# A block mask added to attention scores on TensorE instead of masked query copies, and a first tile that begins with its values

**Profile.** One profiled execution on the slowest core, in us unless ns is written; L12 is line 12 of the kernel. 1 busy time (PEld: TensorE's weight loads), 2 busy tenths in 40 slices (PEclk: granted clock), 3 DMA queues, 4 the chain that ended last, 5 costly groups with the idle time before them and its releaser, 6 DMA issues.

```text
span 850.0 us, 21022 instructions; the slowest of 8 cores (844.2 to 850.0 us)
## 1 busy us (share of the span) xinstructions
PE 765.1 (90%) x7056; PEld 416.9 (49%) x7056; DVE 614.9 (72%) x1350; ACT 597.4 (70%) x789; POOL 269.9 (32%) x255
## 2 busy tenths in 40 slices
PE   0238999999999999999999999899999999999985
PEld 0214444454555555655555554445555555654542
DVE  1125588878878878787767787788878878788643
ACT  2003757766867787888999776668777778889970
POOL 7017316323550343211024227514641144201110
PEclk9999999999999999999999999999999999999997
DMA  8999905341103103132100323232202102020203
GB/s 156 198 224 168 211 8 83 68 149 53 73 27 124 27 12 115 41 111 77 51 26 20 113 78 90 76 100 77 74 26 76 51 27 76 2 101 2 100 26 125
DMA packets 24522, 68.95 MB, mean 81 GB/s; under 512 B 2145, under 2 KB 8417, under 8 KB 24418
## 3 DMA queue, kind: packets, MB, share of 16 engines
q1 hardware_dynamic: 14546, 52.14, 18.7%
q0 software_dynamic: 9872, 15.47, 12.2%
HBM read 66.28 MB, written 16.78 MB: 98 GB/s over the span
## 4 chain that ended last, share of the span: by engine, by line
PE 78%; ACT 5%; DVE 5%; DMA 4%; issue 4%; POOL 2%; another core or an unknown queue 1%; DVEq 0%; ACTq 0%; SPq 0%; POOLq 0%
PE W L376 23%; PE W L522 13%; PE W L385 12%; PE OB L502 8%; PE S L480 7%; DMA KV<-w_ada 3%; PE W L404 3%; ACT PT L612 2%; PE W L451 2%; PE W L396 2%; PE W L368 2%; PE W L409 2%; PE W L425 1%; POOL PT L911 1%; DMA PT<-x 1%
## 5 line engine op out<-in xcount | busy, mean ns | idle before, releaser
L376 PE MATMUL W<-HT,WI 128*128 128x512 bf16 x1024 | 242.3, 382 | 10.8 <-DMA WI<-w_in 8.2
L612 ACT ACTIVATE PT<-S 128x1024 bf16<-128x1024 f32 x224 | 222.6, 1022 | 25.4 <-PE OB L502 13.0
L911 POOL TENSOR_TENSOR PT<-PT,CB 128x512 bf16<-128x512 bf16 x64 | 79.2, 1238 | 297.5 <-ACT PT L608 297.3
L376 PEld LDWEIGHTS W<-HT,WI 128*128 128x128 bf16 x1024 | 95.0, 98 | 117.7 <-issue 20.0
L899 POOL TENSOR_TENSOR RSC<-SM 128x8 bf16<-128x8 f32 x64 | 109.6, 1712 | 124.2 <-DVE SM L678 124.0
L385 PE MATMUL W<-WI,HT 128*128 128x512 bf16 x512 | 120.1, 379 | 0.0
L502 PE MATMUL OB<-KV,PT 128*128 128x65 bf16 x2176 | 109.7, 194 | 7.9 <-POOL PT L911 3.7
L502 PEld LDWEIGHTS OB<-KV,PT 128*128 128x128 bf16 x2176 | 88.8, 97 | 49.3 <-issue 30.0
L545 ACT ACTIVATE SQ<-W 128x512 bf16<-128x512 f32 x64 | 38.1, 596 | 62.9 <-PE W L376 54.9
L385 PEld LDWEIGHTS W<-WI,HT 128*128 128x128 bf16 x512 | 47.3, 97 | 51.0 <-issue 1.7
L522 PE MATMUL W<-WO,YL 128*128 128x512 bf16 x256 | 67.1, 385 | 1.7 <-ACT YA L599 1.3
(11 more groups left out here) (128 smaller groups left out, 1283.1 us busy)
## 6 DMA issues: line engine op xcount, KB each, us to landing
X<-x SPq DMA_DIRECT2D x63, 512.0 KB, 4.2
out<-X SPq DMA_DIRECT2D x32, 512.0 KB, 2.6
WI<-w_in POOLq DMA_DIRECT2D x6, 1024.0 KB, 61.7
KV<-w_ada POOLq DMA_DIRECT2D x8, 512.0 KB, 20.8
WO<-w_ada POOLq DMA_DIRECT2D x8, 256.0 KB, 87.4
WO<-w_out POOLq DMA_DIRECT2D x1, 2048.0 KB, 18.3
QP<-con SPq DMA_DIRECT2D x1, 573.0 KB, 12.0
DW<-dwc POOLq DMA_DIRECT2D x1, 512.0 KB, 67.3
```

The lines of the kernel that those rows point to most:

```text
L376: o = e.matmul(wb(st)[:, :], WI[:, kt, ft * 128:(ft + 1) * 128], HT[:, kt, :], start=(kt == 0), stop=(kt == 7))
L612: e.activation(PT[:, g % 2, :], S[g % 2][:, :], AF.Exp).then_inc(a_ex.sem, a_ex.tick(g))
L911: e.tensor_tensor(p, p, bcast(TRI, [[0, 2], [0, 2], [1, 128]]), ALU.mult).then_inc(g_tri.sem, g_tri.tick(H))
```

**Timings so far.**

| | before |
|---|---|
| time, median of 3 runs | 852.07 us (850.83 to 852.16) |
| time of the profiled execution | 851.57 us |
| its span, slowest core (core 6) | 850.0 us |
| spans of the 8 cores | 844.2 to 850.0 us |
| mean granted TensorE clock, by core | 0.992 to 0.998 |
| TensorE busy | 765.1 us, 90% |
| VectorE, ScalarE, GpSimd busy | 614.9, 597.4, 269.9 us |
| TensorE busy in 0 to 64 us, of 64 | 13.9 us |
| TensorE busy in 64 to 106 us, of 42 | 38.8 us |
| TensorE busy in 212 to 425 us, of 213 | 208.3 us |
| TensorE busy in 637 to 808 us, of 171 | 165.3 us |
| TensorE busy in 830 to 850 us, of 20 | 11.3 us |
| the multiplication into QP, VectorE, 96 steps | 59.6 us |

**Computes.**

```python
D_MODEL = 1024; BATCH = 16; SEQ = 2048; N_HEADS = 8; HEAD_DIM = 64
MOBA_BLOCK = 256; MOBA_TOPK = 3

def hybrid_layer(x, c, w_ada, b_ada, norm_g, w_in, ...):
    shift, scale, gate = jnp.split(jax.nn.silu(c) @ w_ada + b_ada, 3, axis=-1)
    h = rms_norm(x, norm_g) * (1.0 + scale[:, None, :]) + shift[:, None, :]
    xl, gl, q, k, v, ga = jnp.split(h @ w_in, cuts, axis=-1)
    y_lru = rg_lru(causal_depthwise_conv(xl, conv_w, conv_b), ...) * jax.nn.silu(gl)
    q = rms_norm(q.reshape(B, S, N_HEADS, HEAD_DIM), q_norm_g)
    k = rms_norm(k.reshape(B, S, N_HEADS, HEAD_DIM), k_norm_g)
    y_att = moba_attention(q, k, v).reshape(B, S, D_ATTN) * jax.nn.silu(ga)
    return x + gate[:, None, :] * (jnp.concatenate([y_lru, y_att], axis=-1) @ w_out)

# moba_attention, per head and query:
    gate = q . mean(k of block n) for past blocks n
    selected = top 3 of gate over the past blocks
    p = softmax over the keys of the selected blocks and of the own block (causal)
    out = p @ v
```

**Patch.** For a masked group, two more products follow the score products and are added to the same PSUM tile: the stationary operand is one column of the identity, repeated 128 times, which picks the row of the transposed mask that belongs to the pair of heads and the block; the moving operand is that mask row for 256 queries, read twice (512 columns). The mask holds 0 for a chosen block and -1e30 for another, so that the exponential is 0. The steps `es`, `nvs` and `cr`, the copies `QP` and `NVS`, and the constants for them (a second load of 573 KB, `CST2`) are gone, and the mask of a query block is transposed in one step `mt` instead of two. In the first tile the value weights come in 8 parts (`ld_v`), up to three value steps go through these parts together, and the value steps stand ahead of the keys in the new order. All four tiles of x of the first tile are loaded at once, the reloads of x and of the gate bias later. The order strings of all engines are new; the new TensorE order begins `bbabbddcchchihccihh` where the old one began `bbabbcchhcichdich` (`b` is `tr`, `a` is `ada`, `c` is `zk` or `zq`, `d` is `zv`, `h` is `ss`, `i` is `bc`).

```diff
--- before.py
+++ after.py
@@ -18,7 +18,7 @@
 EPS = 1e-6
 NEG = -1.0e30
-C_IDENT, C_TRI, C_IND2, C_ESEL, C_ONES4, C_NBM, NCON = 0, 128, 256, 258, 1154, 1274, 1404
+C_IDENT, C_TRI, C_IND2, NCON = 0, 128, 256, 258
 P_CT, P_BADA, P_NORMG, P_CONVB, P_LBA, P_LBI, P_LAM, P_GQ, P_GK, NPAR = 0, 16, 32, 40, 44, 48, 52, 56, 57, 58
@@ -87,67 +77,62 @@
 G0 = first_groups()
 PE_ORDER = (
...
 ACT_ORDER = (
...
 DVE_ORDER = (
...
 POOL_ORDER = (
...
 def rows():
     q_ = [(n, q) for n in range(NT) for q in (4, 5, 6, 7, 0, 1, 2, 3)]
     us = [(n, u) for n in range(NT) for u in range(4)]
-    late = [H for H in range(64) if (H // 4) % 8 >= 4]
     def row(kind, at=us):
         return [(kind, n, i) for n, i in at]
     ada, gate = [("ada", 0, 0)], [("gate", 0, x) for x in range(4)]
     zqk = [("zk" if q >= 4 else "zq", n, q % 4) for n, q in q_]
     ss, bc = row("ss", q_), row("bc", q_)
-    nvs = [("nvs", n, h) for n in range(NT) if n % 4 >= 2 for h in range(2)]
     sel = [("sel", 0, B) for B in range(16) if B % 8 >= 4]
-    mt = [("mt", 0, P) for P in range(32) if (P // 2) % 8 >= 4]
-    es = [("es", H, i0) for H in late for i0 in range(0, (H // 4) % 8, 2)]
+    mt = [("mt", 0, B) for B in range(16) if B % 8 >= 4]
     qk = [("qk", H, g) for H in range(64) for g in range(G0[H], G0[H + 1])]
     yt = [("yt", 0, B) for B in range(16)]
     ou = [("ou", B, x) for B in range(16) for x in range(4)]
-    pe = [ada, row("tr"), zqk, row("zv"), row("zg"), row("zx"), row("zl"), ss, bc, row("cv"), row("gr"), row("gi"), nvs, sel,
-          mt, es, [("cr", 0, H) for H in late], qk, [("pv", H, g) for k, H, g in qk], yt, ou, gate]
+    pe = [ada, row("tr"), zqk, row("zv"), row("zg"), row("zx"), row("zl"), ss, bc, row("cv"), row("gr"), row("gi"), sel,
+          mt, qk, [("pv", H, g) for k, H, g in qk], yt, ou, gate]
     act = [row("xl"), zqk, row("zv"), row("zg"), row("zx"), row("zl"), row("cv"), row("gr"), row("gi"), row("gx"),
            [("sq", n, p) for n in range(NT) for p in range(2)], mt, yt, qk]
     dve = [ada, row("xl"), row("xn"), row("tr"), zqk, ss, bc, [("km", n, i) for n, i in q_ if i >= 4], row("zx"), row("zl"),
-           row("zg"), row("cv"), row("gi"), row("s1"), row("s2"), row("s3"), nvs, sel, es,
+           row("zg"), row("cv"), row("gi"), row("s1"), row("s2"), row("s3"), sel,
            [("fin", 0, H) for H in range(64)], ou, gate]
-    pool = [row("xl"), ss, row("rx", q_), [("tri", H, G0[H + 1] - 1) for H in range(64)], [("ones", 0, 0), ("cb2", 0, 0), ("wo", 0, 0)]]
+    pool = [row("xl"), ss, row("rx", q_), [("tri", H, G0[H + 1] - 1) for H in range(64)], [("ones", 0, 0), ("wo", 0, 0)]]
     return pe, act, dve, pool
@@ -234,8 +218,6 @@
     WADA = KV[:, 0:16384].rearrange("p (k n) -> p k n", k=8)
     WADG = WO
     CST = OT[:, 0:258]
-    CST2 = QP[:].rearrange("p a i n -> p (a i n)").bitcast(F32)[:, 0:NCON - 258]
-    G1 = QP[:].rearrange("p a i n -> p (a i n)").bitcast(F32)[:, 0:1024]
     X3 = PT[:].rearrange("p a n -> p (a n)").bitcast(F32)
     def xslot(n, u):
@@ -303,6 +286,14 @@
         tfree[st] = wnum[held[-3]] if len(held) >= 3 else "none"
         held.append(rel)
+
+    v_follow = {}
+    for a, b in zip(pe_plan, pe_plan[1:]):
+        if a[0:2] == ("zv", 0) and b[0:2] == ("zv", 0):
+            v_follow[b] = v_follow.get(a, a)
+            if list(v_follow.values()).count(v_follow[b]) > 2:
+                del v_follow[b]
+
     def wn(*st):
         return wnum.get(st, "none")
@@ -376,11 +367,27 @@
                     o = e.matmul(wb(st)[:, :], WI[:, kt, ft * 128:(ft + 1) * 128], HT[:, kt, :],
                                  start=(kt == 0), stop=(kt == 7))
                 o.then_inc(p_w.sem, p_w.tick(wnum[st]))
+            elif k == "zv" and n == 0 and st in v_follow:
+                pass
+            elif k == "zv" and n == 0:
+                run = [st] + [t for t in v_follow if v_follow[t] == st]
+                for t in run:
+                    gw(w, t)
+                    w.wait_ge(d_w, wn("tr", 0, t[2] // 2 * 2))
+                    w.wait_ge(d_w, wn("tr", 0, t[2] // 2 * 2 + 1))
+                for kt in range(8):
+                    w.wait_ge(ld_v[kt], 0)
+                    for t in run:
+                        o = e.matmul(wb(t)[:, :], HT[:, kt, t[2] * 128:(t[2] + 1) * 128], WI[:, kt, 2048:2560],
+                                     start=(kt == 0), stop=(kt == 7))
+                        if kt == 7:
+                            o.then_inc(p_w.sem, p_w.tick(wnum[t]))
             elif k in ("zv", "zg"):
                 c = 4 if k == "zv" else 5
                 w.wait_ge(d_w, wn("tr", n, i // 2 * 2))
                 w.wait_ge(d_w, wn("tr", n, i // 2 * 2 + 1))
-                w.wait_ge(ld_wi[c], 0)
+                if k == "zg":
+                    w.wait_ge(ld_wi[c], 0)
                 for kt in range(8):
                     o = e.matmul(wb(st)[:, :], HT[:, kt, i * 128:(i + 1) * 128], WI[:, kt, c * 512:(c + 1) * 512],
                                  start=(kt == 0), stop=(kt == 7))
@@ -415,16 +422,6 @@
                     o = e.matmul(wb(st)[:, :], bcast(SMB[:, s * 8 + kt:s * 8 + kt + 1], [[0, 128]]),
                                  WADG[:, kt, nh * 512:(nh + 1) * 512], start=(kt == 0), stop=(kt == 7))
                 o.then_inc(p_w.sem, p_w.tick(wnum[st]))
-            elif k == "nvs":
-                nt = 10 if n % 4 == 2 else 14
-                for u in range(4):
-                    w.wait_ge(a_w, wnum["zv", n, u])
-                w.wait_ge(g_con, "ones")
-                w.wait_ge(g_con, "cb2")
-                for t in range(nt):
-                    o = e.matmul(wb(st)[0:112, 0:260], CB[:, C_ONES4 + 7 - t // 2:C_ONES4 + 119 - t // 2],
-                                 VR[:, t, i * 260:(i + 1) * 260], start=(t == 0), stop=(t == nt - 1))
-                o.then_inc(p_w.sem, p_w.tick(wnum[st]))
             elif k == "sel":
                 B = i
                 w.wait_ge(d_km, (B - 1) // 2)
@@ -438,30 +435,10 @@
                                      KMX[:, hp, :].rearrange("p (l i) -> p l i", i=8)[:, :, 0:B % 8], start=True, stop=True)
                 o.then_inc(p_w.sem, p_w.tick(wnum[st]))
             elif k == "mt":
-                w.wait_ge(d_sel, i // 2)
+                w.wait_ge(d_sel, i)
                 for qt in range(2):
-                    o = e.transpose(w16(st)[:, qt * 128:(qt + 1) * 128], UNS[:, qt, i % 2, :], IDENT)
-                o.then_inc(p_w.sem, p_w.tick(wnum[st]))
-            elif k == "es":
-                H, i0 = n, i
-                r0 = H % 2 * 64
-                w.wait_ge(a_w, wn("mt", 0, H // 2))
-                w.wait_ge(g_con, "cb2")
-                for ii in range(min(2, (H // 4) % 8 - i0)):
-                    o = e.matmul(wb(st)[:, ii * 256:(ii + 1) * 256],
-                                 CB[r0:r0 + 48, C_ESEL + (i0 + ii) * 128:C_ESEL + (i0 + ii + 1) * 128],
-                                 UNST[r0:r0 + 48, H // 2 % 2, :], start=True, stop=True)
-                o.then_inc(p_w.sem, p_w.tick(wnum[st]))
-            elif k == "cr":
-                H, hp = i, i % 4
-                r0 = H % 2 * 64
-                w.wait_ge(a_w, wn("mt", 0, H // 2))
-                w.wait_ge(d_nvs, (H // 8, 1))
-                w.wait_ge(d_ob, H - 1)
-                for qt in range(2):
-                    o = e.matmul(OB[:, qt * 130:(qt + 1) * 130], UNST[r0:r0 + 48, H // 2 % 2, qt * 128:(qt + 1) * 128],
-                                 NVS[r0:r0 + 48, hp, :], start=(qt == 0), stop=False)
-                o.then_inc(p_cr.sem, p_cr.tick(H))
+                    o = e.transpose(w16(st)[:, qt * 128:(qt + 1) * 128], UNS[:, qt, :], IDENT)
+                o.then_inc(p_w.sem, p_w.tick(wnum[st]))
             elif k == "qk":
                 H, g = n, i
                 hp, B = H % 4, H // 4
@@ -469,17 +446,25 @@
                 w.wait_ge(d_w, wn("bc", B // 2, hp))
                 w.wait_ge(d_w, wn("bc", B // 2, 4 + hp))
                 w.wait_ge(a_ex, g - 2)
-                if j >= 4 and b < j:
-                    w.wait_ge(d_w, wn("es", H, b // 2 * 2))
-                q = QP[:, H % 2, b, :] if (j >= 4 and b < j) else QR[:, B % 4, hp, :]
+                masked = j >= 4 and b < j
+                if masked:
+                    w.wait_ge(a_w, wn("mt", 0, B))
+                q = QR[:, B % 4, hp, :]
                 for slot in range(2):
                     t = b * 2 + slot
                     q0 = 128 if (b == j and slot) else 0
                     c0 = slot * 256
                     kk = KR[:, t // 4, hp, (t % 4) * 128:(t % 4 + 1) * 128]
-                    e.matmul(S[g % 2][:, c0:c0 + 256 - q0], kk[0:64, :], q[0:64, q0:256], start=True, stop=True)
-                    o = e.matmul(S[g % 2][:, 512 + c0:512 + c0 + 256 - q0], kk[64:128, :], q[64:128, q0:256],
-                                 start=True, stop=True)
+                    for hl in range(2):
+                        r = slice(hl * 64, hl * 64 + 64)
```

(112 more changed lines are left out.)

62 lines of the change are left out of this document (21 added, 41 removed).

**Estimate beforehand.** The prediction took TensorE as the bound, busy for 765.1 of 850.0 us. It summed 14 us (TensorE work), 2 us (waits) and 6 us (head) to 22 us saved, giving 830 us, range 818 to 844 us.

**After the run.** The edit saved 2.4% of the run time.

The changed kernel takes 831.27 us (median of 4 runs, 830.29 to 831.41) against 852.12 us of the kernel before. The ratio is 0.9757, with a 95% interval of 0.9745 to 0.977, so it is 20.9 us faster, and inside the range of the prediction. The profiled execution took 831.22 us, with a span of 829.6 us on core 3.

A forecast was written before the change was run, and what follows sets the result against it.

The forecast's parts named there:

- 14 us of TensorE work: Net gain in TensorE's queue: 52.8 us of spreading, sums and corrections go, 38.7 us of mask products come in.
- 2 us of waits on the chain over VectorE: Short TensorE waits on the VectorE multiplications of masked queries, 2 us saved; VectorE's lost 59.6 us otherwise lay beside TensorE.
- 6 us at the head: Before the first key products: four value steps, 7 us, fill an 8.24 us gap; with load effects, 6 us gained.
- TensorE as the bound: Whole kernel: TensorE, busy 765.1 of 850.0 us, sets the time; nearly all its idle time lies at head and end.
- The price of what goes: Spreading of the choice (31.9 us), sums of values (12.1) and corrections (8.8) leave TensorE's queue, together 52.8 us.
- The price of the mask products: Two 512-column products for each of 176 groups run side by side on array halves: 0.22 us a group, 38.7 us.
- The rival of 871 us: Mask products don't run side by side: 352 at 0.22 us, 77 us, kernel about 871 us; chance of slower 0.08.
- A product taken out in between counts almost in full: Between head and end of TensorE's queue, a removed product's time comes off the kernel almost whole; 52.8 us removed.

**Why the prediction's time was right and most of its sum was not.**

The kernel went from 852.1 to 831.3 us where 830 us were forecast. The sum was 14 us of TensorE work saved by the swap of masked queries for a mask, 2 us of waits on the chain over VectorE and 6 us at the head. Its total was met, and its parts were not.

**The cause.** The gain came with the new orders of the four engines, a part of the change that the prediction gave no price. The swap alone, in the old orders, took 861.3 us, 9 us more than before (ratio 1.0098, 1.0072 to 1.0123). With the new loads and the new head as well it took 858.5 us, and from there to the changed kernel only the order strings differ. The new orders bring the remaining 27.2 us, to 831.3 us. Between these last two, TensorE's idle time between its products falls from 60.7 to 44.0 us, and 10 us of that are waits for the exponentials and for the causal triangle that GpSimd multiplies into them (17.7 to 7.7 us). The time that its products hold it, from start to start, falls by 9.6 us: 4 us are 40 changes between the full and the divided array fewer (320 instead of 360, at 0.1 us), up to an estimated 3.6 us are the granted clock (mean of the profiled core 0.988, and 0.992 after), and the rest stays open. The orders of all four engines changed together; which of them brings how much wasn't tried. With the mask products left out, new orders and head bring 31 us as well (841.4 to 810.4 us), so they are no repair of the mask products' own cost.

**What the swap gives to the orders.** The swap frees VectorE of 96 multiplications. In the old orders this is worth nothing: with the multiplications cut to a few columns and read by nobody the kernel took 851.45 us, against 851.8 us with full ones that nobody reads. In the new orders they cost time: put back as dead work, evenly spread, they made the changed kernel 9.6 us slower (840.9 us), in bursts ahead of the step that frees the output bank 26.1 us slower (857.4 us). So up to about 10 of the 27 us of the orders need the freed VectorE; the 9.6 us belong to this placing of the dead work, and another may cost less. What the new orders would bring to a kernel that keeps masked queries altogether, its products on TensorE too, wasn't tried.

**TensorE as the bound: right, but not its idle time.** It is busy for 91% of the span after. The prediction put nearly all idle time at the head and the end; in the kernel before 22.9 of the 84.9 us lay in between (106 to 830 us), and after 14.5 of 71.6 us do (106 to 808 us), so 8.4 of the 13.3 us of idle time that the change saved were there.

**The price of what goes: wrong.** The prediction took 52.8 us, the busy time of the three groups (31.9, 12.1 and 8.8 us). From start to start they hold TensorE for 37.3 us (20.8, 11.0 and 5.5 us). A matmul of 256 columns is shown with 271 ns, while the next one of the kind begins some 110 ns after it; the busy time of a small group counts tails that lie under the next product. This was the step that failed first: it made a gain of 14 us out of a swap that is nearly even, 38.9 us out (the second transpose of each mask among it) and 36.3 us in with the new orders, 38.7 us out and 39.6 us in with the old ones. The Trainium skill says in the note at the head of the page "Perfetto Trace Analysis", of judging how close a kernel is to its roofline, that matmul busy time is a bad metric, because matmuls are pipelined. For the price of a group the traces here agree: 52.8 us by busy time, 37.3 us from start to start.

**The price of the mask products: right.** Two products of 512 columns for the two halves of the array run side by side, repeated operands and all: 0.20 us a group by starts (120.3 us with and 84.9 us without them in the old orders, over 176 groups), where 0.22 us were forecast. The rival of 871 us, products one after the other, is refuted. But such a price is not the time: taking them out again saved 19.9 us of the kernel's time in the old orders and 20.9 us in the new, not 35 us. One part is idle time, waits for ScalarE's exponentials above all (between products from 66.7 to 77.7 us in the old orders, from 44.0 to 50.1 us in the new). The other part goes with the clock: the remaining products take 7 and 8 us longer, while the mean granted clock of the profiled core is 0.982 instead of 0.990 and 0.992, from which I estimate 6.6 and 7.9 us.

**"A product taken out in between counts almost in full": wrong.** The steps that went had stood between score products and the products that use their exponentials. With them gone from the old orders, TensorE's waits for the exponentials and the triangle went from 10.0 to 18.5 us; the new orders put other products there, and the waits are 7.7 us.

**The waits on the masked queries, 2 us: wrong, and small.** With scores that wait for none of them, the kernel before took 851.8 us, ratio 0.9988 (0.9973 to 1.0003).

**The head, 6 us: right in kind, half in size.** Only two of four value steps stand ahead of the keys in the new order; the prediction counted four, although the letters of the order were there to read. It also priced them at 0.22 us a product, and the 16 that do stand there took 5.70 us, 0.36 us each, as TensorE runs at half pace for most of them. With weights at 54.8 instead of 57.5 us and 16 products ahead of them, TensorE has 4.9 us more of busy time by 106 us, of which an estimated 3.6 us is work and the rest the slow pace; on the chip, in the old orders, the head gave 2.8 us (858.5 against 861.3 us).

So +9 for the swap, -3 for the head and -27 for the orders were met by -14, -2 and -6 by accident. Had the old orders been kept, the same prices without the head (14 and 2 us, 836 us) would have missed the 861 us by 25 us, and in sign.

**What to carry to other kernels.**

In a kernel whose engines run fixed orders, steps can't be priced one by one: the same swap was +9 us in the old orders and part of -21 us with orders made for it, and 46 us taken from VectorE were worth nothing until the orders were new. Before pricing a removed product, look at what it stood between, and take products by the distance of their starts, not by their busy time. A change of a kernel that also rewrites its orders has an unpriced term as large as any other, so the range must be wide for it, and the part without new orders is the first thing to run. Ask also what the granted clock does when work is taken out: of the 35 us that the mask products hold TensorE, an estimated 7 to 8 went that way.

**What the runs showed of the hardware.**

A change between products over all 128 rows and products on half of the rows costs 0.1 us of TensorE: 0.31 us instead of 0.21 us from the start of one 512-column product to the next kind (702.84 to 703.15 us in the trace after). The change from scores to the 48-row products of the old kernel had no such cost. In its trace a spreading product (L451) starts 10 ns after a score product on the other half of the rows, and the next score product 0.11 us later, as among score products alone:

```profile
811.42 0.27 PE L480 MATMUL S<-QP,KV 64*128 64x256 bf16 x1
811.43 0.27 PE L451 MATMUL W<-UNST,CB 48*128 48x256 bf16 x1
811.54 0.38 PE L481 MATMUL S<-QP,KV 64*128 64x256 bf16 x2
```

The slow clock took a part of the head's gain, but the old head paid it too. Windows of TensorE after: stretch, length, busy, granted clock, DMA share, GB/s.

```profile
47.00:52.00 5.00, 3.42 (x12) 1.00 1.10 223
52.00:57.00 5.00, 2.16 (x8) 0.88 1.04 255
57.00:62.00 5.00, 5.00 (x26) 0.78 1.16 164
62.00:64.00 2.00, 0.83 (x12) 1.00 1.17 163
```

After the idle 4.4 us ahead of the keys the granted clock is 0.88 and 0.78 in the mean, a mix of the 2.4 and the 1.2 GHz levels with 3.4 us at the lower one (2 x 5 x (0.12 + 0.22)). The 16 products at 54.84 us take 5.30 us, where 16 at full clock take 3.61 us (at 63.71 us), so it costs 1.7 us.

In the kernel before the same 16 products took 6.00 us. The window there shows a granted clock of 1.00, but the weight loads of the products are 0.43 us apart, twice the 0.216 us of full pace, until 62.42 us:

```profile
57.00:62.00 5.00, 4.55 (x11) 1.00 1.11 274
```

```profile
57.83 0.15 PEld L376 LDWEIGHTS W<-HT,WI 128*128 128x128 bf16 x1 [0.28 <-issue]
58.26 0.15 PEld L376 LDWEIGHTS W<-HT,WI 128*128 128x128 bf16 x1 [0.28 <-issue]
...
62.42 0.53 PEld L376 LDWEIGHTS W<-HT,WI 128*128 128x128 bf16 x3 [0.18 <-issue]
```

The value steps of the new head begin in the same way, 0.43 us apart from 44.71 to 48.93 us, under a shown clock of 1.00. So at the head of these traces the distance of the starts tells the pace, and the column of the granted clock does not. Before, TensorE runs at half pace for 5.0 us (57.45 to 62.42), after for 4.2 and 3.4 us: the new head has 2.6 us more of it, which costs 1.3 us.

Taking work from TensorE in the middle of the kernel also cost clock. In the new orders without the mask products all eight cores of the profiled execution have a mean of 0.981 to 0.988, with them 0.990 to 0.996. First a stretch without them, then the same time in the changed kernel:

```profile
752.00:758.00 6.00, 4.45 (x60) 1.00 0.41 117
758.00:769.00 11.00, 9.84 (x87) 0.54 0.01 2
```

```profile
758.00:769.00 11.00, 10.96 (x128) 1.00 0.18 54
```

After 6 us in which TensorE was busy for only 4.45 us, waiting for exponentials in between, the clock was granted at 0.54 in the mean for the next 11 us.
